# A decoder trunk with routed experts: the slot table made by one-hot matmuls on the chip instead of scattered to DRAM and read back

## The chip, the cores and the metric

The program runs on the 8 NeuronCores of one Trainium2 chip. Each core takes 2048 of the 16384 tokens and runs the same program; no core waits for another. The metric is the device time of the slowest core, in microseconds (us). Engines: PE (TensorE), DVE (VectorE), ACT (ScalarE), POOL (GpSimd) and SP (SyncE, which here only issues DMAs). POOL's DMAs go through the software queue q0, SP's through the hardware queue q1.

## The reference

Two layers on x (2, 8192, 1024). Layer 0 mixes tokens by sliding-window attention, layer 1 by chunked gMLP gating. After each mixer comes a mixture of 32 experts (4 groups of 8):

```python
group_onehot = one_hot(top_k(softmax(t @ w_group_router + b), 1))
sel_logits = sum((t @ w_expert_router + b).reshape(-1, 4, 8) * group_onehot[:, :, None], axis=1)
top_vals, top_idx = top_k(sel_logits, 2)             # two experts a token
top_w = softmax(top_vals) * g_p
...
act = silu(gate) * up * combine                       # per expert, F = 256
y = y + act @ w_down
x = layer_norm(alpha * x + (1 + gate) * y)            # after each mixer and each expert layer
```

## The kernel before

**Stages.** A core's 2048 tokens are 16 tiles of 128 (`NT = 16`). In order: attention for 16 tiles with the routing of layer 0 beside it, experts of layer 0 (e = 0 to 31, up to 256 slots each), gMLP for 16 tiles with the routing of layer 1 beside it, experts of layer 1, a last combine and norm. Every engine runs its own in-order program, written out by hand (`pe_program`, `dve_program` and so on) and joined by semaphores (`wait_ge`, `then_inc`; `Signal.at` names the value). Nothing is reordered by a scheduler: the place of a line in its engine's loop is the place of the instruction. `take` gives PE the next PSUM bank of a small ring.

**Routing.** In the attention loop (t = 0 to 19) a tile is routed two turns later: each engine ends its turn with `route(0, t - 2)`; in the gMLP loop (four steps `cb` to a turn) `route(1, t - 2)` stands in step `cb == 2`. I write T for that second argument. PE's `logits(l, T)` makes a tile's 36 router logits. Tiles are routed in groups, `GROUPS = [(0, 4), (4, 4), (8, 4), (12, 3), (15, 1)]` (first tile, number). `route_turn(T)` gives a group its parts: "a" (DVE, the one-hot choice of two experts, `route_a`) at its last tile, "b" (PE, `counts`: cumulative counts by matmul) and "c" (DVE, `route_c`: each token's rank in its expert) one turn later, "w" (DVE, `route_w`: the two weights) two turns later. So "c" falls on T = 4, 8, 12, 15, 16, "w" on T = 5, 9, 13, 16, 17, and "a" on T = 3, 7, 11, 14, 15.

**The slot table.** `route_c` ends with seven small operations that turn expert and rank into an address `idx`. POOL's `put` then scatters the token numbers of a tile, 128 four-byte elements a DMA and two DMAs a tile, to `tab_d` in DRAM. After the last, SP loads 8192 entries back into `slots` (L2200), and DVE makes `slots[:, 64:128]` from them (L1694, L1696). POOL's `fetch(e)` gathers the token rows of expert e from `xh` by `slots` (L1999), two DMAs of 128 rows each. Between routing and experts stands a branch on `flag` (the dense path, if an expert has more than 256 tokens; not taken here): each engine waits for `flag`, loads it and jumps.

**Orders that the change touches.** On PE, in the attention loop, `queries`, `logits` and `route` end a turn, and the next begins with `job()` (L645) and `qkv(t + 1)` (L678). On DVE the same turn ends with `queries` (L1387), `stats` of tile t-1, `logits` (the copy L1457 out of PSUM), `neg_mean` (L1435) and `route`; the next begins with `rope` (L1370), which needs `qkv`. In the gMLP loop PE goes from `logits` straight to the next `gV` (L980). On POOL the loads of experts 2 and 3 of layer 0 (`load_expert`, L1914) stand behind the last `put`. After the branch the experts wait for weights: a slot of the ring of four is loaded again when `down(e)` has freed it.

## Time and profile before

| | |
|---|---|
| time, median of 3 runs | 1940.28 us (1930.14 to 2006.52) |
| the profiled execution | 1941.68 us, span 1940.6 us (core 5, the slowest) |
| spans of the cores | 1905.7 to 1940.6 us |
| attention with routing, to the flag | to about 520 us of the span |
| experts of layer 0 | from about 546 to 945 us |
| gMLP with routing, to the flag | to about 1500 us |
| experts of layer 1, then the last combine | from about 1537, last part to 1940 us |
| busy: PE, DVE, ACT, POOL | 64%, 62%, 33%, 28% of the span |

A time is that of the slowest core. The profile is one execution; times in it are microseconds from the span's start. The share of busy time is a mean over stages with different limits, so the stages are read one by one.

### The profile page before, as it was taken

Reading aid. Unit: us, or ns where it says so; the run is one execution under the profiler, and the core shown is the slowest. Engines: PE = TensorE matmul, PEld = TensorE weight load, DVE = VectorE, ACT = ScalarE, POOL = GpSimd, SP = SyncE. Lnnn points to the kernel's source line nnn. Section 1 sums busy time; section 2 is a strip of 40 time slices with the busy share of each in tenths; the row PEclk is TensorE's granted clock in tenths of the full one; section 3 lists DMA queues with packets and bytes.
Section 4 is the critical chain, followed back from the end, with each engine's and each line's share of the span. In section 5 each row is a group of like instructions: output and inputs, shape, how many; then the busy total and the mean of one; then the engine's idle time right before and its main releaser. Section 6 shows DMA issues by size and latency. Waiting matters only on the chain.

```text
span 1940.6 us, 26118 instructions; the slowest of 8 cores (1905.7 to 1940.6 us)
## 1 busy us (share of the span) xinstructions
PE 1249.1 (64%) x9655; PEld 768.3 (40%) x9655; DVE 1210.5 (62%) x2519; ACT 646.6 (33%) x1255; POOL 548.7 (28%) x642
## 2 busy tenths in 40 slices
PE   1578778886155654566078998989992275778700
PEld 1344444444044443444034544444441253555400
DVE  3356666767554663475177777677776265568679
ACT  1345555543121221122034444344541122222233
POOL 2141101112353443243101111311213253445335
PEclk9879898898577887789589999999996598889955
DMA  9989998937869999999986999999999679899996
GB/s 160 191 170 143 103 131 105 127 64 94 86 136 227 229 243 235 230 215 218 210 184 119 171 157 158 141 171 160 128 128 174 183 218 288 228 263 248 276 296 231
DMA packets 115207, 351.11 MB, mean 181 GB/s; under 512 B 33640, under 2 KB 33640, under 8 KB 110581
## 3 DMA queue, kind: packets, MB, share of 16 engines
q0 software_dynamic: 74064, 194.72, 63.1%
q1 hardware_dynamic: 41002, 154.56, 27.1%
q8 instruction: 82, 1.34, 0.3%
q14 instruction: 59, 0.48, 0.1%
HBM read 442.96 MB, written 154.28 MB: 308 GB/s over the span
## 4 chain that ended last, share of the span: by engine, by line
DMA 37%; DVE 28%; PE 26%; issue 5%; ACT 2%; POOL 1%; another core or an unknown queue 1%; SPq 0%; DVEq 0%; POOLq 0%; ACTq 0%
DMA sb_W<-moe_w 19%; PE bank L925 6%; PE bank L678 5%; DMA ys<-sb_hT,sb_slots 4%; DMA xd<-sb_hT 3%; DMA sb_hT<-xd 3%; DMA sb_W<-attn_w_qkvP 2%; PE bank L1028 2%; PE bank L939 2%; DVE sb_x L1853 2%; DVE sb_hT L1817 2%; PE bank L775 2%; PE bank L980 2%; PE bank L907 2%; DMA sb_slots<-tab 2%
## 5 line engine op out<-in xcount | busy, mean ns | idle before, releaser
L925 PE MATMUL bank<-sb_hT,sb_W 128*128 128x256 bf16 x1984 | 271.3, 297 | 182.7 <-DMA sb_W<-moe_w 182.6
L925 PEld LDWEIGHTS bank<-sb_hT,sb_W 128*128 128x128 bf16 x1984 | 204.8, 106 | 221.9 <-issue 182.0
L1662 DVE TENSOR_SCALAR sb_hT<-bank,sb_H 128x256 bf16<-128x256 f32 x256 | 126.7, 536 | 217.6 <-PE bank L907 209.8
L1214 ACT ACTIVATE sb_hT<-bank,sb_H 128x256 bf16<-128x256 f32 x256 | 130.4, 562 | 258.0 <-PE bank L907 246.0
L1878 POOL TENSOR_TENSOR sb_rstdt<-sb_mvt,sb_eps_t 128x1 f32<-128x1 f32 x48 | 8.9, 186 | 491.1 <-DVE sb_mvt L1431 491.1
L1224 ACT ACTIVATE sb_R<-bank 128x512 f32<-128x512 f32 x64 | 38.2, 597 | 289.2 <-PE bank L925 279.9
L1028 PE MATMUL bank<-sb_W,sb_Z 128*128 128x512 bf16 x512 | 130.7, 402 | 0.0
L980 PE MATMUL bank<-sb_x,sb_Z 128*128 128x512 bf16 x512 | 126.6, 392 | 6.4 <-DVE sb_cact_rep L1769 3.7
L1999 POOL DMA_INDIRECT sb_hT<-xh,sb_slots x64 | 68.1, 1065 | 192.4 <-PE bank L907 137.0
L991 PE MATMUL bank<-sb_x,sb_Z 128*128 128x512 bf16 x512 | 121.4, 380 | 0.0
L939 PE MATMUL bank<-sb_W,sb_R 128*128 128x512 bf16 x496 | 118.6, 381 | 0.0
L2009 POOL DMA_INDIRECT ys<-sb_hT,sb_slots x88 | 92.7, 1053 | 86.3 <-DVE sb_hT L1682 70.9
L1682 DVE TENSOR_TENSOR sb_hT<-bank,sb_gtbf 128x512 f32<-128x512 f32 x176 | 109.0, 681 | 9.0 <-DMA ys<-sb_hT,sb_slots 8.9
L678 PE MATMUL bank<-sb_W,sb_hT 128*128 128x512 bf16 x384 | 112.5, 446 | 0.0
L907 PE MATMUL bank<-sb_ident,sb_hT 128*128 128x128 bf16 x512 | 47.4, 238 | 89.0 <-DMA sb_hT<-xh,sb_slots 76.6
L1143 ACT ACTIVATE sb_xnb<-sb_hT,sb_nmr,sb_rstdt 128x1024 bf16<-128x1024 f32 x24 | 29.8, 1240 | 194.9 <-DVE sb_nmr L1435 188.9
L1761 DVE BATCH_NORM_STATS2 sb_Z<-sb_hT 128x6 f32<-128x512 f32 x64 | 44.4, 694 | 75.7 <-ACT sb_hT L1241 72.4
L1370 DVE TENSOR_TENSOR sb_tA<-sb_qk,sb_cosT 128x640 f32<-128x640 f32 (+1 forms) x34 | 27.5, 808 | 82.0 <-PE bank L724 58.1
L907 PEld LDWEIGHTS bank<-sb_ident,sb_hT 128*128 128x128 bf16 x512 | 38.1, 107 | 102.0 <-issue 77.6
L1931 POOL DMA_INDIRECT tab<-sb_tokid,sb_idx x64 | 65.6, 1026 | 44.0 <-DVE sb_idx L1535 23.8
L1670 DVE TENSOR_TENSOR sb_R<-sb_R,bank 128x512 bf16<-128x512 f32 x64 | 43.9, 685 | 50.5 <-PE bank L925 33.2
L980 PEld LDWEIGHTS bank<-sb_x,sb_Z 128*128 128x128 bf16 x512 | 49.5, 100 | 65.2 <-issue 10.4
(276 smaller groups left out, 2780.5 us busy)
## 6 DMA issues: line engine op xcount, KB each, us to landing
...
sb_x<-xin SPq DMA_DIRECT2D x16, 512.0 KB, 12.2
...
```

The lines of the kernel that those rows point to most:

```text
L678: pe(pe.queue.matmul(banks[nb][:], hsrc[:, k, :], Wqkv[:, k, nb * 512:(nb + 1) * 512], start=(k == 0), stop=False))
L907: ins = pe(pe.queue.matmul(banks[b2][:, k2 * 256 + j * 128:k2 * 256 + (j + 1) * 128], hrow[e % 4][:, j, k * 128:(k + 1) * 128], ident[:], ...
L925: ins = pe(pe.queue.matmul(banks[b][:, f * 256:(f + 1) * 256], wgu[:, k, fc:fc + 128], hTe[i][:, k, :], start=(k == 0), stop=(k == 7)))
L939: ins = pe(pe.queue.matmul(banks[b][:], actx[e % 2][:, c, j * 128:(j + 1) * 128], wdn[:, c, nb * 512:(nb + 1) * 512], start=(c == 0), stop ...
L980: pe(pe.queue.matmul(banks[b][:], hTg[t % 3][:, k, :], win[cb][:, k, :], start=(k == 0), stop=False))
L991: pe(pe.queue.matmul(banks[b][:], hTg[t % 3][:, k, :], win[4 + cb][:, k, :], start=(k == 0), stop=False))
L1028: ins = pe(pe.queue.matmul(banks[OB[nb]][:], gatedT[i % 2][:, j, :], wo2[cb][:, j, nb * 512:(nb + 1) * 512], start=(cb == 0 and j == 0), s ...
L1214: ins = act(act.queue.activation(out=hTe[e % 2][:, k, :], in_=banks[0][:, k2 * 256:(k2 + 1) * 256], func=AF.Identity, scale=H1[haff][:, k: ...
L1662: ins = dve(dve.queue.tensor_scalar(out=hTe[e % 2][:, k, :], in0=banks[1][:, k2 * 256:(k2 + 1) * 256], scalar1=H1[haff_i][:, k:k + 1], sca ...
L1682: dve(dve.queue.tensor_tensor(out=y[:, j, nb * 512:(nb + 1) * 512], in0=banks[4 + 2 * j + nb][:], in1=gtbf[:, nb * 512:(nb + 1) * 512], op ...
L1999: pool(pool.queue.indirect_dma_start(out=hrow[e % 4][:, j, :], out_offset=None, in_=xh_d, in_offset=bass.IndirectOffsetOnAxis(ap=slots[:, ...
L2009: pool(pool.queue.indirect_dma_start(out=ys_d, out_offset=bass.IndirectOffsetOnAxis(ap=slots[:, 2 * e + j:2 * e + j + 1], axis=0), in_=ysb ...
```

## The change

The scatter, the table in DRAM, its loading back and `tokid`, `idx` and the `trash` addresses go. DVE makes, for each tile u and each of its two choices k, three one-hot or scaled one-hot rows (`hot_of`: 128, 64 and 64 elements, bf16, out of a loaded `iota`); PE multiplies them (`table`: two matmuls of 128 columns) to the tile's part of the table; DVE adds it to `tabf`. After the last tile, `slots_of` (six DVE operations) makes both halves of `slots`. Ranks lose three small operations of `route_c`. `HOT_AT` sets the turn: tiles 0 to 7 one a turn at T = 4 to 11, 8 and 9 at T = 12, 10 and 11 at T = 13, 12 and 13 at T = 15, 14 and 15 at T = 16. POOL's gather waits for `slots` as before. Two of the three zeroings of `hrow` in layer 1 stand earlier, in the gMLP loop.

```diff
+        HOT_AT = {}
+        for g, (t0, n) in enumerate(GROUPS):
+            for j in range(n):
+                HOT_AT[t0 + j] = t0 + n + (j if g < 2 else j // 2)
...
 # pe_program
+            def table(l, u):
+                b = take("tab", l, u)
+                pe.wait_ge(*dve_route.at("hot", l, u))
+                for k in range(2):
+                    ins = pe(pe.queue.matmul(banks[b][:, 0:128], hotP[u % 2][:, k, :],
+                                    hotV[u % 2][:, k].rearrange("p h c -> p (h c)"), start=(k == 0), stop=(k == 1)))
+                ins.then_inc(*pe_route.next("tab", l, u))
+                freed[b] = (dve_route.at("tab", l, u),)
...
             def route(l, t):
                 for part, g in route_turn(t):
                     if part == "b":
                         counts(l, g)
+                for u in hot_turn(t):
+                    table(l, u)
...
 # dve_program, route_c
-                link(dve(dve.queue.scalar_tensor_tensor(out=hi_, in0=rk_, scalar=64.0, in1=hi_, op0=ALU.mult, op1=ALU.add)))
-                link(dve(dve.queue.tensor_tensor(out=hi_, in0=hi_, in1=tr, op=ALU.subtract)))
-                link(dve(dve.queue.tensor_tensor(out=hi_, in0=hi_, in1=v12[:, :, ts], op=ALU.mult)))
-                tell(dve(dve.queue.tensor_tensor(out=ix[:, :, ts], in0=hi_, in1=tr, op=ALU.add)), dve_route, l, g, "idx")
+                link(dve(dve.queue.tensor_scalar(out=hi_, in0=rk_, scalar1=128.0, scalar2=None, op0=ALU.is_ge)))
+                dve(dve.queue.scalar_tensor_tensor(out=place2[:, :, 0:n], in0=hi_, scalar=-128.0, in1=rk_, op0=ALU.mult, op1=ALU.add))
+                link(dve(dve.queue.scalar_tensor_tensor(out=cell2[:, :, 0:n], in0=eb_, scalar=1.0 / 128.0, in1=hi_, op0=ALU.mult, op1=ALU.add)))
...
+            def hot_of(l, u):
+                j = u - GROUPS[GROUP_OF[u]][0]
...
+                for k in range(2):
+                    dve(dve.queue.tensor_scalar(out=hotP[u % 2][:, k, :], in0=iota[:], scalar1=place2[:, k, j:j + 1], scalar2=None,
+                                      op0=ALU.is_equal))
+                    dve(dve.queue.tensor_scalar(out=hotV[u % 2][:, k, 0, :], in0=iota[:, 0:64], scalar1=cell2[:, k, j:j + 1], scalar2=lane,
+                                      op0=ALU.is_equal, op1=ALU.mult))
+                    ins = dve(dve.queue.tensor_scalar(out=hotV[u % 2][:, k, 1, :], in0=iota[:, 0:64], scalar1=cell2[:, k, j:j + 1],
+                                            scalar2=float(k * NT + u + 1), op0=ALU.is_equal, op1=ALU.mult))
+                ins.then_inc(*dve_route.next("hot", l, u))
...
+                if "c" in parts:
+                    for u in hot_turn(t):
+                        if GROUP_OF[u] < parts["c"]:
+                            hot_of(l, u)
+                    route_c(l, parts["c"])
+                for u in hot_turn(t):
+                    if "c" not in parts or GROUP_OF[u] == parts["c"]:
+                        hot_of(l, u)
+                if "a" in parts:
+                    route_a(l, parts["a"])
+                for u in hot_turn(t):
+                    table(l, u)
+                if NT - 1 in hot_turn(t):
+                    slots_of(l)
...
 # pool_program
-                put(0, t - 2)
...
 # sp_program, experts
-                sp.wait_ge(*tab_put.at(l, NT - 1, 1))
...
-                sp(sp.queue.dma_start(out=slots[:, 0:64], in_=tab_d[l][0:8192, :].rearrange("(p n) o -> p (n o)", p=128)
```

**Where the instructions stand, PE, attention loop, end of the turn of T = 8 and start of the next.** Before (L800, L801: logits; L808, L809: counts; L645: job; L678: qkv):

```order
433 L699 MATMUL bank<-sb_ident,sb_rot 128x128 x8
434 L800 MATMUL bank<-sb_wr,sb_xnb 128x36 x8
435 L801 MATMUL bank<-sb_brr,sb_onesrow 128x36
436 L808 MATMUL bank<-sb_maskb,sb_utm 128x128
437 L809 MATMUL bank<-sb_maskb,sb_onesm 128x128
438 L645 MATMUL bank<-sb_cact_rep,sb_A 128x1 x16
439 L678 MATMUL bank<-sb_W,sb_hT 128x512 x8
```

The same place of the changed kernel, whose lines are numbered 17 higher here (L834 is `table`):

```order
437 L716 MATMUL bank<-sb_ident,sb_rot 128x128 x8
438 L817 MATMUL bank<-sb_wr,sb_xnb 128x36 x8
439 L818 MATMUL bank<-sb_brr,sb_onesrow 128x36
440 L825 MATMUL bank<-sb_maskb,sb_utm 128x128
441 L826 MATMUL bank<-sb_maskb,sb_onesm 128x128
442 L834 MATMUL bank<-sb_R 128x128 x2
443 L662 MATMUL bank<-sb_cact_rep,sb_A 128x1 x16
444 L695 MATMUL bank<-sb_W,sb_hT 128x512 x8
```

The two matmuls of `table`, with their wait for DVE, stand ahead of the job and the projection of the next tile. In the gMLP loop they stand in the same way between the logits and the next `gV`.

**DVE, attention loop, the turn of T = 13 in the changed kernel** (L1485: copy of the logits; L1463: `neg_mean`; L1530 to L1536: `route_w`; L1570 to L1574: `hot_of`; L1584: the addition to `tabf`):

```order
709 L1485 COPY sb_R<-bank 128x36
710 L1463 SCALAR_TENSOR_TENSOR sb_nmr<-sb_mvt,sb_rstdt 128x1
711 L1530 TENSOR_REDUCE sb_R<-sb_R 128x4
...
717 L1536 TENSOR_TENSOR sb_wsel<-sb_R 128x2x4
718 L1570 TENSOR_SCALAR sb_R<-sb_iota,sb_R 128x128
719 L1572 TENSOR_SCALAR sb_R<-sb_iota,sb_R,sb_rconst 128x64
720 L1574 TENSOR_SCALAR sb_R<-sb_iota,sb_R 128x64
...
730 L1584 TENSOR_TENSOR sb_slots<-sb_slots,bank 128x128 x2
731 L1451 TENSOR_SCALAR sb_xnb<-bank,sb_H_1 128x128 x4
```

What PE waits for (row 729 and its like at each T) stands behind the statistics, the logits copy, `neg_mean` and the parts "w" and "c" of that turn, and ahead of part "a".

**POOL, end of the attention loop.** Before (L1878, L1879: the inverse deviation of tiles 14 and 15; L1931: scatter; L1914: loads of experts 2 and 3):

```order
90 L1878 TENSOR_TENSOR sb_rstdt<-sb_mvt,sb_eps_t 128x1
91 L1879 TENSOR_TENSOR sb_rstdt<-sb_rstdt,sb_mhalf 128x1
92 L1931 DMA tab<-sb_tokid,sb_idx 12288x1 x4
93 L1878 TENSOR_TENSOR sb_rstdt<-sb_mvt,sb_eps_t 128x1
94 L1879 TENSOR_TENSOR sb_rstdt<-sb_rstdt,sb_mhalf 128x1
95 L1931 DMA tab<-sb_tokid,sb_idx 12288x1 x12
```

Changed:

```order
83 L1936 TENSOR_TENSOR sb_rstdt<-sb_mvt,sb_eps_t 128x1
84 L1937 TENSOR_TENSOR sb_rstdt<-sb_rstdt,sb_mhalf 128x1
85 L1936 TENSOR_TENSOR sb_rstdt<-sb_mvt,sb_eps_t 128x1
86 L1937 TENSOR_TENSOR sb_rstdt<-sb_rstdt,sb_mhalf 128x1
87 L1972 DMA sb_W<-moe_w 128x3x2048 x2
88 L2347 TENSOR_LOAD sb_flag
```

The loads of experts 2 and 3 (row 87) stood behind twelve scatters and now stand behind tile 15's inverse deviation.

## Rows read from the trace of the kernel before

**Rows 1.** The page's part 4: the chain that ended last, by engine.
```profile
DMA 37%; DVE 28%; PE 26%; issue 5%; ACT 2%; POOL 1%; another core or an unknown queue 1%; SPq 0%; DVEq 0%; POOLq 0%; ACTq 0%
```

**Rows 2.** Windows, gMLP before T = 4: bounds, length, busy us (count) of PE, PEld, DVE, ACT, POOL; clock; DMA.
```profile
1040.00:1152.00 112.00, 110.08 (x669) 56.87 (x668) 83.31 (x151) 54.47 (x109) 16.08 (x31) 1.00 0.95 160
```

**Rows 3.** Timeline, attention loop around T = 10: start, duration, instruction.
```profile
416.82 0.54 PE L645 MATMUL bank<-sb_cact_rep,sb_A 128*128 128x1 bf16 x16 [2.07 <-DVE sb_gtbm L1387]
...
418.81 0.20 DVE L1457 COPY sb_R<-bank 128x36 f32<-128x36 f32 x1
...
419.66 0.16 DVE L1435 SCALAR_TENSOR_TENSOR sb_nmr<-sb_mvt,sb_rstdt 128x1 f32<-128x1 f32 x1 [0.65 <-POOL sb_rstdt L1879]
...
425.56 0.83 DVE L1370 TENSOR_TENSOR sb_tA<-sb_qk,sb_cosT 128x640 f32<-128x640 f32 x1 [5.47 <-PE bank L724]
```

**Rows 4.** Timeline, gMLP loop, PE and DVE at T = 4 and T = 5.
```profile
1184.57 1.89 PE L980 MATMUL bank<-sb_x,sb_Z 128*128 128x512 bf16 x8
...
1187.39 0.20 DVE L1457 COPY sb_R<-bank 128x36 f32<-128x36 f32 x1
1187.69 0.19 DVE L1519 TENSOR_TENSOR sb_R<-bank,sb_rb 128x32 f32<-128x32 f32 x1
...
1192.25 0.17 DVE L1535 TENSOR_TENSOR sb_idx<-sb_R,sb_rconst 128x8 int32<-128x8 f32 x1
...
1220.61 0.17 DVE L1502 TENSOR_REDUCE sb_R<-sb_R 128x4 f32<-128x16 f32 x1
...
1221.73 0.17 DVE L1508 TENSOR_TENSOR sb_wsel<-sb_R 128x8 f32<-128x8 f32 x1
```

**Rows 5.** Timeline, DVE operations of 96 and 128 elements.
```profile
1479.95 0.43 DVE L1488 TENSOR_TENSOR sb_R<-sb_R 128x96 bf16<-128x96 f32 x2
...
1483.50 1.37 DVE L1423 TENSOR_SCALAR sb_gtbm<-bank,sb_H 128x128 bf16<-128x128 f32 x4 [2.47 <-PE bank L787]
```

**Rows 6.** Groups of PE's instructions, 1152 to 1436 us: busy, mean ns, idle before and releaser.
```profile
L1005 PE MATMUL bank<-sb_Z,sb_R 128*128 128x256 bf16 x72 | 18.6, 283 | 20.0 <-DVE sb_R L1777 20.0
L1014 PE MATMUL bank<-sb_ident,sb_cact_rep 128*128 128x128 bf16 x144 | 14.9, 230 | 9.4 <-DVE sb_cact_rep L1769 9.4
```

**Rows 7.** Timeline, PE, the same eight matmuls in two turns of gMLP.
```profile
1189.11 1.89 PE L1028 MATMUL bank<-sb_W,sb_Z 128*128 128x512 bf16 x8
...
1238.65 0.37 PE L1005 MATMUL bank<-sb_Z,sb_R 128*128 128x256 bf16 x1 [4.68 <-DVE sb_R L1777]
...
1239.88 3.62 PE L1028 MATMUL bank<-sb_W,sb_Z 128*128 128x512 bf16 x8
```

**Rows 8.** The chain of waits, attention loop after T = 4: start, us, what.
```profile
267.94 21.93 DMA sb_fmb<-post_ln_bT
```

**Rows 9.** The chain of waits, between routing and experts, both layers.
```profile
523.98 10.70 DMA sb_slots<-tab
...
537.60 8.67 DMA sb_hT<-xh,sb_slots
...
1512.10 19.22 DMA sb_slots<-tab
...
1534.23 2.18 DMA sb_hT<-xh,sb_slots
```

**Rows 10.** Timeline around the branch, both layers.
```profile
519.35 0.15 DVE L1538 TENSOR_SCALAR sb_flag<-sb_R 128x1 int32<-128x1 f32 x1
...
521.82 1.62 POOL L1914 DMA_DIRECT2D sb_W<-moe_w  x2
...
1500.10 0.15 DVE L1538 TENSOR_SCALAR sb_flag<-sb_R 128x1 int32<-128x1 f32 x1
...
1511.35 1.76 DVE L1688 MEMSET sb_R<- 128x2048 bf16 x1 [9.80 <-issue]
```

**Rows 11.** Windows, end of layer 0's routing and the wait for its experts; columns as in rows 2.
```profile
510.00:522.00 12.00, 0.24 (x2) 0.13 (x2) 7.44 (x42) 0.21 (x1) 6.00 (x7) 0.50 0.45 39
522.00:547.00 25.00, 0.32 (x4) 0.35 (x5) 2.49 (x4) 1.28 (x1) 9.55 (x10) 0.50 0.95 155
```

122 lines of the change are left out of this document (56 added, 66 removed).

## The prediction

> **What bounds the kernel now.** I read the chain of waits first. It runs through DMA, DVE and PE in nearly equal parts [rows 1], so no engine bounds the whole, and the stages must be read apart. The expert stages are the DMA part (weights by a ring of four slots). In the attention stage the chain goes round once a tile: PE's projection, DVE's rope and norms, PE's output projection, DVE's copy of the queries, PE's next projection. The timeline shows its two halves: at T = 10 PE starts its job at 416.82 us, right after DVE's copy frees the bank, and DVE, done with its own end of the turn, idles 5.47 us until the new projection lets rope start at 425.56 [rows 3]. In gMLP PE is the bound: 110.08 of 112 us busy [rows 2]. Then the two gaps between routing and experts: PE has nothing to do there while the table is scattered, read back and used. The read-back takes 10.70 us in layer 0 and 19.22 us in layer 1 [rows 9].
>
> **What goes: the table's way through DRAM.** Before, `slots` is complete at 523.98 + 10.70 + 0.5 = 535.2 us and at 1512.10 + 19.22 + 0.5 = 1531.8 us [rows 9]. In the changed kernel DVE has, ahead of the flag, three more tiles to make one-hot rows for (2.7 us by the price below) and two additions (0.7), less two times three small operations of 0.2 each (1.2): the flag comes 2.2 us later, at 521.7 and 1502.5 [rows 10]. Behind it come tile 15's rows (0.9), PE's two matmuls with their hand-overs (0.6), two additions (0.5) and six operations for `slots` (1.2): 3.2 us, so `slots` stands at about 524.9 and 1505.7, or 10 and 26 us earlier.
>
> What is late next? The branch, and the DMAs. In layer 1 DVE's first instruction behind the branch starts 11.1 us after the flag was made (1500.25 to 1511.35) [rows 10]; POOL jumps too, so its first gather can hardly come before 1502.5 + 10 = 1512.5 instead of 1533 (the second starts at 1534.23 [rows 9]). It then lands in a busy DMA: between 2.18 us (idle engines) and 8.67 us (behind weights) [rows 9], I take 6, so PE starts at 1519 to 1520 instead of 1536.7: **-16 us** (bounds -26 and -8). In layer 0 the loads of experts 2 and 3 were issued at 521.82 [rows 10], behind the last scatter, and kept the DMA engines 0.95 busy until 547, after they had been 0.45 busy from 510 to 522 [rows 11]; the rows of expert 0 landed at 546.3, with them. Now these loads go out some 25 us earlier and use the idle time, but make the branch slower. Gather at 527 to 532, landed by about 537: **-9 us** (bounds -16 and 0). The experts after it are paced by loads that wait for `down(e)`, so an earlier start should carry through. Sum of both: **-25 us**.
>
> The Trainium skill, "DMA: Bandwidth & Descriptors", section "Anatomy of one DMA — SWDGE (gpsimd) path", gives a DMA a fixed cost of about 2 us beside its bytes. By it, an estimate, a last scatter and a read-back would be worth 4 us a layer, and the gain 8 us in place of 25. The trace disagrees (10.70 and 19.22 us), and the trace decides.
>
> **What comes: one-hot rows on DVE.** No row shows these six operations. Two operations of 96 elements take 0.43 us together, four of 128 elements out of PSUM 1.37 us [rows 5]. From these: 0.2 us for one of 128 and 0.13 for one of 64, or **0.9 us** a tile; bounds 0.5 (if 16-bit data goes faster) and 1.7 (if each costs 0.28 to 0.34). I take 0.9, nearest to the pair in rows 5. POOL loses 64 scatters; nobody waits for their place except the loads already told.
>
> The Trainium skill, "VectorE: DVE Perf Modes", section "What auto-detection actually checks", says that a one-source operation whose 16-bit tensors both lie in SBUF takes four elements a cycle. By it the six would shrink towards the lower bound, an estimate of 0.5 us, and the forecast would fall by some 9 us; no run so far shows it.
>
> **What comes: PE waits for them.** This is the term that decides. PE's `table` stands ahead of the next tile's work, and PE runs in program order; it waits for `hot_of`, which DVE reaches only behind statistics, the logits copy, `neg_mean` and, on some turns, "c" or "w".
>
> Attention: before, PE goes on at 416.82 and DVE ends `neg_mean` at 419.82 [rows 3]: 3.0 us. The same distance at the nine turns T = 5 to 13 is 2.4 to 3.0, together 25.4. Each adds 0.1 + 0.9 + 0.35 (hand-over, rows, PE's two matmuls) = 1.35, together 12.2. Part "c" of four tiles runs 1187.69 to 1192.42, 4.7 us, less 0.6: 4.1; part "w" 1220.61 to 1221.90, 1.25 with its link [rows 4]. "c" at T = 8 and 12: 8.2; "w" at T = 5, 9, 13: 3.8; the second tile at T = 12 and 13: 2.2. Sum 51.8. T = 4 costs nothing, since the chain then waits 21.93 us for a small load [rows 8]. Nothing covers the rest: what PE does next is the projection for which DVE idles 5.47 us already, so DVE's idle time only grows. DVE's own additions, and part "a", lie in that idle time.
>
> gMLP: PE goes on at 1184.57, DVE ends the logits copy at 1187.59 [rows 4], 3.0 us again, since the residual and statistics after PE's last product come first. Ten turns, T = 4 to 13: 10 x (3.0 + 1.35) = 43.5; "c" three times 12.3, "w" three times 3.8, second tiles 2.2: 61.8. Here something is given back. Between 1152 and 1436 PE already waits 20.0 + 9.4 us for DVE at L1005 and L1014 [rows 6], because DVE falls behind at "a" and "c", or waits for tiles from DRAM. After a turn in which PE waited, DVE is level with it, so these waits should vanish but for 3.6 us ahead of T = 4: -25.8. What remains is 36.
>
> The clock: behind a wait of 4.68 us eight matmuls take 3.62 us in place of 1.89 [rows 7], the granted clock having gone from 2.4 to 1.2 GHz: +1.7 for a gap. Ten new gaps less four old ones: +10 in gMLP. In attention the first product after the job runs at the lower clock already in most turns: +5 for a longer stay. PE's waits are exposed for 51.8 + 5 = **+57 us** in attention and 36 + 10 = **+46 us** in gMLP.
>
> **Sum.** 57 + 46 - 25 = +78 us on the profiled execution's 1941.7: 2020. The median of the runs is 1.4 below it: **2018 us**, 4% slower.
>
> **The rivals.**
> *The table is the bound, PE's wait is hidden.* If DVE had the rows ready when PE comes, only the gaps between the stages would count: 1940 - 25 = 1915, down to 1900 with both gains at their bounds. The point from which it decides is DVE's lead over PE at the end of a turn; the rows show DVE 3.0 us behind at both places, before it has even begun. For it speaks only the length of the gaps. Chance 0.06.
> *The stages give back more.* The DMA engines are 0.95 busy in gMLP [rows 2], and a slower PE lets tiles and casts come earlier; DVE, level with PE, may save it waits in attention too. With half of the 103 us given back: 1940 + 52 - 25 = 1967. Against it: only two of PE's waits in gMLP go back to a DMA that landed late. Chance 0.11.
> *The clock stays low.* If each of the 19 gaps costs twice the 1.7 us, and attention runs its whole projection (25 matmuls) at 1.2 GHz, +30 to +40: 2050. For it speaks that the gaps are 4.4 to 9 us long, against the 4.68 of rows 7. Chance 0.12.
> *The change doesn't shorten the gaps.* If the branch or the gather behind weights takes all that the table gives, the -25 is about 0: 2043. Chance 0.06.
> The forecast has the rest, 0.65.
>
> **How the numbers follow.** The forecast's own bounds are the one-hot price (23 exposed tiles: -9 to +18), the clock (15 left out, or doubled), the give-back (10 to 40 in place of 25.8) and the gaps (-42 to -8). They do not all fall on one side: 1985 to 2045. The range that leaves out no more than 2 in 10 takes in most of the second and third rival: 1968 to 2048. A measurement of this kernel tells a change from none at about 2%, 1902 to 1979. Faster by more than that: 0.04 (part of the first rival). Within: 0.12 (its rest, and most of the second rival). Slower: 0.84.
>
> **What would show it.** In the changed profile PE should have a wait for DVE of 4 us or more, up to 9, ahead of L834 at T = 5 to 13 in both stages; rope's idle time should be longer by the same; L1033 and L1042 (old L1005, L1014) should wait for almost nothing; the matmuls behind each wait should come in pairs of lengths as in rows 7. The period of a tile should grow from 23 to 27 us in attention and from 27 to some 32 in gMLP. In the gaps, `slots` should stand 3 us behind the flag and the first gather should follow the jump. Wrong would make it: one-hot rows well under 0.5 us, a PE that was waiting for something else at that place anyway, or gaps that shrink by 40 us or more.

## The result, and the profile after

The changed kernel takes 2006.22 us, median of 5 runs (1990.38 to 2072.61), against 1940.28 for the kernel before: a ratio of 1.031, 95% interval 1.026 to 1.036. The forecast was 2018. The profiled execution has a span of 2005.2 us on its slowest core, again core 5, against 1940.6. Every kernel here also has executions that are some per cent longer whatever its code; they count in the medians and not in the ratios, which is why 2006.22 / 1940.28 is more than 1.031.

A table tells where the 64.6 us arose. The marks are the start of PE's bias matmul of a tile's logits (L801 before, L818 after) and of the experts' gate and up matmuls (L925, L953), all in the timeline of core 5; the last column but one has the same differences in the mean of the eight cores. The last down matmul is taken at its start.

| stretch | before | after | difference | mean of 8 cores | forecast |
|---|---|---|---|---|---|
| start to logits of tile 4, attention | 262.5 | 268.1 | +5.6 | +1.3 | 0 |
| attention, logits of tile 4 to 15 | 240.3 | 291.7 | +51.4 | +51.1 | +57 |
| logits of tile 15 to first gate matmul, layer 0 | 48.1 | 31.0 | -17.1 | -14.6 | -9 |
| layer 0's experts, to layer 1's first logits | 519.9 | 516.4 | -3.5 | -0.7 | 0 |
| gMLP, first logits to those of tile 15 | 414.3 | 454.9 | +40.6 | +46.6 | +46 |
| logits of tile 15 to first gate matmul, layer 1 | 55.7 | 35.3 | -20.4 | -25.1 | -16 |
| layer 1's experts, to the last down matmul | 295.8 | 304.9 | +9.1 | -2.7 | 0 |
| rest | 103.9 | 102.9 | -1.0 | +0.5 | 0 |

The chain of waits has turned over: DMA was its largest part [rows 1], now PE is.

```profile
PE 38%; DVE 27%; DMA 27%; issue 4%; ACT 2%; POOL 1%; DVEq 0%; SPq 0%; another core or an unknown queue 0%; ACTq 0%; POOLq 0%
```

The groups of PE's instructions say what it stands in front of. First the attention loop, 290 to 532 us:

```profile
L695 PE MATMUL bank<-sb_W,sb_hT 128*128 128x512 bf16 x168 | 52.5, 469 | 0.0
L834 PE MATMUL bank<-sb_R 128*128 128x128 bf16 x18 | 3.6, 301 | 49.0 <-DVE sb_R L1574 49.0
```

and the gMLP, 1189 to 1497 us:

```profile
L1056 PE MATMUL bank<-sb_W,sb_Z 128*128 128x512 bf16 x288 | 69.1, 383 | 0.0
L1033 PE MATMUL bank<-sb_Z,sb_R 128*128 128x256 bf16 x72 | 18.0, 276 | 4.2 <-DVE sb_R L1832 4.2
L1042 PE MATMUL bank<-sb_ident,sb_cact_rep 128*128 128x128 bf16 x144 | 14.2, 222 | 2.2 <-DVE sb_cact_rep L1824 2.2
L834 PE MATMUL bank<-sb_R 128*128 128x128 bf16 x16 | 3.2, 300 | 44.4 <-DVE sb_R L1574 44.4
```

L834 is the table matmul. PE stood idle for 49.0 and 44.4 us ahead of it, each time until L1574, the last of the six one-hot operations. These windows end before the stages do; up to tile 15's logits (290 to 560 and 1189 to 1562 us) it is

```profile
L834 PE MATMUL bank<-sb_R 128*128 128x128 bf16 x22 | 4.3, 301 | 57.0 <-DVE sb_R L1574 57.0
L834 PE MATMUL bank<-sb_R 128*128 128x128 bf16 x24 | 4.7, 300 | 59.4 <-DVE sb_R L1574 59.4
```

In return the waits of [rows 6], 20.0 and 9.4 us, have shrunk to 4.2 and 2.2. The other side of the same thing is rope's idle time, DVE's groups from 290 to 532 us:

```profile
L1398 DVE TENSOR_TENSOR sb_tA<-sb_qk,sb_cosT 128x640 f32<-128x640 f32 x15 | 12.4, 825 | 48.0 <-PE bank L741 47.7
```

The same group in the kernel before had 22.0 us there, 21.1 of them for PE:

```profile
L1370 DVE TENSOR_TENSOR sb_tA<-sb_qk,sb_cosT 128x640 f32<-128x640 f32 x14 | 11.6, 825 | 22.0 <-PE bank L724 21.1 <-ACT sb_W L1115 0.6
```

One turn in full, attention at T = 10, in the timeline:

```profile
451.94 0.18 PE L818 MATMUL bank<-sb_brr,sb_onesrow 128*128 128x36 bf16 x1
...
453.35 1.29 DVE L1415 CAST sb_gtbm<-bank 128x512 bf16<-128x512 f32 x2
454.56 0.68 DVE L1457 BATCH_NORM_STATS2 sb_st<-sb_x 128x6 f32<-128x512 f32 x1
...
456.18 0.20 DVE L1485 COPY sb_R<-bank 128x36 f32<-128x36 f32 x1
...
457.02 0.16 DVE L1463 SCALAR_TENSOR_TENSOR sb_nmr<-sb_mvt,sb_rstdt 128x1 f32<-128x1 f32 x1 [0.64 <-POOL sb_rstdt L1937]
...
457.21 0.25 DVE L1570 TENSOR_SCALAR sb_R<-sb_iota,sb_R 128x128 bf16<-128x128 bf16 x1
457.38 0.30 DVE L1572 TENSOR_SCALAR sb_R<-sb_iota,sb_R,sb_rconst 128x64 bf16<-128x64 bf16 x1
457.59 0.23 DVE L1574 TENSOR_SCALAR sb_R<-sb_iota,sb_R 128x64 bf16<-128x64 bf16 x1
...
458.39 0.40 PE L834 MATMUL bank<-sb_R 128*128 128x128 bf16 x2 [6.26 <-DVE sb_R L1574]
...
459.05 3.57 PE L695 MATMUL bank<-sb_W,sb_hT 128*128 128x512 bf16 x8
...
462.83 1.89 PE L695 MATMUL bank<-sb_W,sb_hT 128*128 128x512 bf16 x8
```

PE is done with the logits at 452.12. DVE gets to this tile's one-hots only at 457.21, behind the queries' cast, the statistics, the logits copy and `neg_mean`, and PE stands for 6.26 us. The first eight matmuls behind the wait take 3.57 us, the next eight 1.89: the granted clock is 1.2 GHz over the first eight (a share of 0.50 from 459.05 to 462.60) and 2.4 over the next (1.00 from 462.90), the same pair of durations as in [rows 7].

At T = 4 of the gMLP DVE is in part "c" as well, and PE waits 8.17 us. These lines also give the price of the one-hots:

```profile
1228.87 0.16 DVE L1559 SCALAR_TENSOR_TENSOR sb_R<-sb_R 128x8 f32<-128x8 f32 x1
1229.06 0.25 DVE L1570 TENSOR_SCALAR sb_R<-sb_iota,sb_R 128x128 bf16<-128x128 bf16 x1
...
1229.95 0.23 DVE L1574 TENSOR_SCALAR sb_R<-sb_iota,sb_R 128x64 bf16<-128x64 bf16 x1
...
1230.24 0.39 PE L834 MATMUL bank<-sb_R 128*128 128x128 bf16 x2 [8.17 <-DVE sb_R L1574]
...
1230.43 3.62 PE L1008 MATMUL bank<-sb_x,sb_Z 128*128 128x512 bf16 x8
```

From 1229.06 to the last end at 1230.18 it is 1.12 us; where two tiles follow each other (572.39, 573.43) they are 1.04 apart.

Between routing and experts of layer 0 (flag, `slots`, first gather, first transposes):

```profile
575.53 0.15 DVE L1562 TENSOR_SCALAR sb_flag<-sb_R 128x1 int32<-128x1 f32 x1
...
578.60 0.23 DVE L1594 TENSOR_TENSOR sb_slots<-sb_R 128x64 int32<-128x64 f32 x1
...
579.95 1.12 POOL L2038 DMA_INDIRECT sb_hT<-xh,sb_slots  x1 [26.06 <-DVE sb_wsel L1536]
...
585.28 1.01 PE L935 MATMUL bank<-sb_ident,sb_hT 128*128 128x128 bf16 x8 [7.99 <-DMA sb_hT<-xh,sb_slots]
```

The flag, the branch and the first gather lie within 4.4 us. `slots`, for which the gather waits, stands 3.3 us behind the flag, and the gather goes out 1.1 us behind it. In place of the 10.70 us of read-back and 8.67 us of gather [rows 9] there are 5.3 us from the gather's issue to PE's start. The two loads of experts 2 and 3 were issued at 552.33 and had nearly landed: the DMA share is 0.99 up to the flag and 0.62 behind it, against 0.95 over the whole gap before [rows 11]:

```profile
560.00:575.70 15.70, 1.54 (x10) 0.53 (x8) 13.71 (x79) 0.21 (x1) 0.00 (x0) 0.50 0.99 170
575.70:585.00 9.30, 0.40 (x2) 0.13 (x2) 5.13 (x23) 1.28 (x1) 4.22 (x4) 0.50 0.62 117
```

### The profile page after: what moved, and what is told of

The parts are those of the page before. It is cut to its first block, busy times and chain, and to the rows that moved or that the text cites. A ratio compares the mean times of both kernels' runs of the same rounds, so it can differ in the third digit from the quotient of the medians.

```text
span 2005.2 us, 26416 instructions; the slowest of 8 cores (1959.5 to 2005.2 us)
## 1 busy us (share of the span) xinstructions
PE 1287.0 (64%) x9719; PEld 785.9 (39%) x9719; DVE 1249.6 (62%) x2718; ACT 647.8 (32%) x1255; POOL 483.2 (24%) x579
## 4 chain that ended last, share of the span: by engine, by line
PE 38%; DVE 27%; DMA 27%; issue 4%; ACT 2%; POOL 1%; DVEq 0%; SPq 0%; another core or an unknown queue 0%; ACTq 0%; POOLq 0%
DMA sb_W<-moe_w 19%; PE bank L953 7%; PE bank L695 5%; PE bank L1056 4%; PE bank L1008 4%; PE bank L1019 4%; PE bank L967 2%; DMA sb_W<-attn_w_qkvP 2%; PE bank L792 2%; DMA ys<-sb_hT,sb_slots 2%; DVE sb_x L1911 2%; PE bank L935 2%; DMA sb_A<-adaP 1%; DMA sb_hT<-xd 1%; DVE sb_hT L1872 1%
## 5 line engine op out<-in xcount | busy, mean ns | idle before, releaser
L953 PE MATMUL bank<-sb_hT,sb_W 128*128 128x256 bf16 x1984 | 275.4, 300 | 185.9 <-DMA sb_W<-moe_w 181.8
L953 PEld LDWEIGHTS bank<-sb_hT,sb_W 128*128 128x128 bf16 x1984 | 207.1, 107 | 226.4 <-issue 186.5
L1008 PE MATMUL bank<-sb_x,sb_Z 128*128 128x512 bf16 x512 | 140.9, 425 | 5.0 <-ACT sb_Z L1165 2.7
L1019 PE MATMUL bank<-sb_x,sb_Z 128*128 128x512 bf16 x512 | 125.0, 388 | 0.0
L1056 PE MATMUL bank<-sb_W,sb_Z 128*128 128x512 bf16 x512 | 123.7, 385 | 0.0
L695 PE MATMUL bank<-sb_W,sb_hT 128*128 128x512 bf16 x384 | 121.5, 474 | 0.0
L834 PE MATMUL bank<-sb_R 128*128 128x128 bf16 x64 | 12.6, 301 | 148.6 <-DVE sb_R L1574 148.6
L1816 DVE BATCH_NORM_STATS2 sb_Z<-sb_hT 128x6 f32<-128x512 f32 x64 | 44.4, 694 | 95.3 <-ACT sb_hT L1269 92.8
L1008 PEld LDWEIGHTS bank<-sb_x,sb_Z 128*128 128x128 bf16 x512 | 53.6, 108 | 71.5 <-issue 24.4
L1019 PEld LDWEIGHTS bank<-sb_x,sb_Z 128*128 128x128 bf16 x512 | 51.7, 101 | 64.9 <-issue 8.8
L1143 ACT ACTIVATE sb_W<-bank 128x512 bf16<-128x512 f32 x128 | 71.2, 617 | 12.0 <-PE bank L741 12.0
## 6 DMA issues: line engine op xcount, KB each, us to landing
sb_x<-xin SPq DMA_DIRECT2D x16, 512.0 KB, 11.1
```

Of the source, the lines that this page charges most:

```text
L695: pe(pe.queue.matmul(banks[nb][:], hsrc[:, k, :], Wqkv[:, k, nb * 512:(nb + 1) * 512], start=(k == 0), stop=False))
L953: ins = pe(pe.queue.matmul(banks[b][:, f * 256:(f + 1) * 256], wgu[:, k, fc:fc + 128], hTe[i][:, k, :], start=(k == 0), stop=(k == 7)))
L1008: pe(pe.queue.matmul(banks[b][:], hTg[t % 3][:, k, :], win[cb][:, k, :], start=(k == 0), stop=False))
L1019: pe(pe.queue.matmul(banks[b][:], hTg[t % 3][:, k, :], win[4 + cb][:, k, :], start=(k == 0), stop=False))
L1056: ins = pe(pe.queue.matmul(banks[OB[nb]][:], gatedT[i % 2][:, j, :], wo2[cb][:, j, nb * 512:(nb + 1) * 512], start=(cb == 0 and j == 0), s ...
L1143: act(act.queue.activation(out=PT[g % 2][:, blk, :], in_=banks[4 + blk][:], func=AF.Exp, scale=0.125)).then_inc(*act_at.next("PT", t, g, blk))
```

## The experiments

Eleven kernels in twelve runs, on three chips. The kernel before took 1942.66 beside four of them (wait alone, a turn later, one layer alone), 1956.92 beside four more (rows twice, loads late, tiles 12 and 13) and 1944 to 1946 us beside the last four; ratios are to these. The stages are measured as in the table, on each run's slowest core: attention from tile 4's logits to tile 15's, gMLP from tile 3's, the gaps as in the table.

| kernel | us | ratio (95%) | attention | gap 0 | gMLP | gap 1 |
|---|---|---|---|---|---|---|
| before | 1940.28 | 1 | 240.3 | 48.1 | 333.2 | 55.7 |
| changed | 2006.22 | 1.031 (1.026 to 1.036) | 291.7 | 31.0 | 373.9 | 35.3 |
| wait alone | 2034.23 | (profiled run: 2005.4) | 280.6 | 43.2 | 362.8 | 47.9 |
| a turn later | 1916.42 | 0.985 (0.979 to 0.992) | 249.7 | 34.8 | 339.2 | 37.8 |
| the same, again | 1919.12 | 0.990 (0.985 to 0.994) | 246.1 | 32.8 | 341.4 | 36.6 |
| later in layer 0 only | 1957.48 | 1.007 (1.003 to 1.011) | 256.1 | 36.7 | 374.1 | 33.6 |
| later in layer 1 only | 1960.30 | 1.008 (1.004 to 1.011) | 291.2 | 31.0 | 341.5 | 37.6 |
| rows twice | 2043.34 | 1.044 (1.040 to 1.049) | 304.0 | 35.1 | 388.5 | 35.9 |
| later, rows twice | 1957.17 | 0.998 (0.994 to 1.002) | 262.0 | 38.3 | 352.2 | 40.3 |
| loads late | 2018.94 | 1.034 (1.028 to 1.039) | 290.3 | 45.4 | 373.8 | 37.4 |
| 12 and 13 later too | 1936.47 | 0.990 (0.986 to 0.994) | 247.6 | 38.8 | 337.2 | 36.8 |
| GpSimd's one-hots | 1914.99 | 0.988 (0.983 to 0.992) | 240.8 | 49.0 | 332.3 | 39.6 |
| and gathers first | 1912.77 | 0.982 (0.978 to 0.987) | 247.5 | 31.4 | 332.0 | 42.4 |
| later, gathers first | 1919.19 | 0.988 (0.984 to 0.992) | 256.6 | 30.6 | 340.8 | 36.3 |

Runs with the table a turn later in attention and the rows made once on VectorE read 246.1 to 256.6 there, so differences of less than 10 us in that column mean little. The gMLP column is steadier: 337.2 to 341.5 over the five of the same kind. The mean of the eight cores of a profiled run is steadier still: these same runs have 249.7 to 250.8 us in attention and 339.2 to 339.8 in gMLP, the kernel before 239.9 and 328.0, the changed one 291.0 and 374.1.

**The wait alone.** Into the kernel before goes one marker of VectorE and PE's wait for it, in PE's and DVE's `route(l, t)`:

```
+                if t in SYNC:                                   # PE, behind the counts
+                    pe.wait_ge(*dve_route.at("sync", l, t))
...
+                if t in SYNC:                                   # DVE, behind "w" and "c", ahead of "a"
+                    dve(dve.queue.memset(R[:, 1880 + SYNC.index(t):1881 + SYNC.index(t)], 0.0)).then_inc(*dve_route.next("sync", l, t))
```

> The kernel before (its table goes over DRAM as ever), with one wait more for PE in each turn in which the changed kernel has table matmuls: for a memset of one column that VectorE does where the changed kernel makes its one-hots. No one-hots, no table matmuls, no additions. Theory 1: the wait costs what it costs in the changed kernel, less the one-hots themselves (1.04 us a tile, 12 to 14 us a layer): 53 - 14 in attention and 41 - 12 in the gMLP, less 8 that layer 1's experts take back, with the gaps of the kernel before: 1941 + 60 = about 2001 us, slower than the kernel before by 3%. Theory 2 (the added work on VectorE is the price, not the place of the wait): 1941 to 1955 us. Theory 3 (PE's stops lower the clock and the clock costs) gives the same as theory 1 in time, and shows in the granted clock of matmuls behind the stop.

The median is 2034.23 us over four runs between 2005.4 and 2067.2, so there is no ratio; the profiled run took 2005.4, near the 2001 expected. Its stages lengthen by 40.3 and 29.6 us (42.2 and 33.9 in the mean of the eight cores), without one one-hot row. The wait shows ahead of whatever PE does next, in attention (290 to 515 us)

```profile
L651 PE MATMUL bank<-sb_cact_rep,sb_A 128*128 128x1 bf16 x256 | 8.9, 164 | 43.2 <-DVE sb_R L1557 43.2
```

and behind it the projection runs as slowly as in the changed kernel (a mean of 479 ns a matmul, against 469 there and 445 before); the mean granted clock over attention is 0.82 of full speed, 0.80 in the changed kernel and 0.88 before. Theory 1 stands, theory 2 is out as the whole story. The changed kernel's stages are another 11.1 us longer each: 12 tiles' one-hots at 1.04 would be 12.5.

**The matmuls a turn later.** In the changed kernel PE's table matmuls and DVE's additions of tiles 0 to 11 move one turn back, behind the one-hots they read:

```
+        def tab_at(l, u):
+            return HOT_AT[u] + (1 if u < 12 and l in (0, 1) else 0)
...
-                for u in hot_turn(t):
+                for u in tab_turn(l, t):
                     table(l, u)
```

> The changed kernel, with the table matmuls of tiles 0 to 11 (and VectorE's addition of them) one turn later than the one-hots that they read, in both layers; tiles 12 to 15 as in the changed kernel, so that the table is complete at the same turn. The one-hots, the matmuls and the additions are the same in number. Theory 1, PE stands in its own queue in front of a table matmul until VectorE has come to the one-hots of that very turn: the one-hots are then made a turn ahead, PE's idle time in front of the table falls from 49.0 + 44.4 us to what tiles 12 to 15 have (some 8 us a layer), the gaps between routing and experts stay as short as in the changed kernel, and the time is 1941 - 39 (the two gaps) + 8 (given back in layer 1's experts) + some 5 for what is left = about 1915 us, 4.6% below the changed kernel and 1.3% below the kernel before. Theory 2, VectorE has no room for the 32 x (1.04 + 0.28) us = 42 us of added work, and PE waits for it wherever it reads: the idle time moves from the table to the next matmuls that wait for VectorE, and the time stays at 1980 to 2006 us. Theory 3, the mean clock is what costs: it would fall no less here, and the time stays above 1980 us.

It came to 1916.42 us where 1915 was expected, and to 1919.12 on a second occasion. That the number fits so well is in part luck: in the mean of the eight cores the stages stay 10.6 and 12.2 us above the kernel before, where some 5 in all were expected, the gaps shrink by 33 us where 39 were expected, and the spans are 16.6 us shorter where the sum had 26.

> The kernel with the table matmuls of tiles 0 to 11 one turn later, once more, as the pair of the kernel with GpSimd's one-hots on the same chip: 0.985 of the kernel before, as the first time.

The ratio to the kernel before is 0.985 and 0.990, a small gain, but both intervals lie below 1; against the changed kernel it is 4 to 4.5%. PE's idle time ahead of the table (L840 here) is gone from the gMLP, and the old waits of [rows 6] are back. Groups of PE's instructions, 1148 to 1487 us, only those that waited for DVE:

```profile
L1039 PE MATMUL bank<-sb_Z,sb_R 128*128 128x256 bf16 x84 | 20.9, 275 | 18.6 <-DVE sb_R L1842 18.6
L1048 PE MATMUL bank<-sb_ident,sb_cact_rep 128*128 128x128 bf16 x172 | 17.4, 225 | 18.1 <-DVE sb_cact_rep L1834 18.1
```

**In one layer alone.** The same edit with `l in (0,)` and with `l in (1,)`.

> The changed kernel with the table matmuls of tiles 0 to 11 one turn later in layer 0 only (attention). Theory 1 (PE's place in its own queue): attention gives back the 53 us that its last logits came late by, less some 5 for tiles 12 to 15, and the rest stays: 2006 - 48 = about 1958 us. Theory 2 (VectorE's added work is the price): 1995 to 2006 us.

> The changed kernel with the table matmuls of tiles 0 to 11 one turn later in layer 1 only (the gMLP). Theory 1: the gMLP gives back the 41 us that it took longer, less some 5 for tiles 12 to 15, and the idle time in front of the loops over the gate's matmuls (6.4 us in the changed kernel) goes back towards the 29.4 us of the kernel before: 2006 - 36 = about 1970 us. If the parts of theory 1 add up, the three kernels with a table a turn later stand at after - 48, after - 36 and after - 84. Theory 2: 1995 to 2006 us.

1957.48 and 1960.30 us, beside 1958 and 1970 expected. The stage that was edited goes back (256.1 and 341.5 us), the other one stays at 291.2 and 374.1, as in the changed kernel. By these medians, against the 2006.22 of the changed kernel's own occasion, the halves are worth 49 and 46 us, and together 95 where the kernel with both gains 90: they add up.

**The rows twice.** In the changed kernel, and in the one a turn later:

```
+                for again in range(2):
                     for k in range(2):
                         ...
+                    if again == 0:
+                        link(ins)
```

> The changed kernel, with the six one-hot operations of each tile done twice before PE is released (the second six write the same rows again, behind a wait of VectorE for the first six). Everything else is as in the changed kernel. Added: 1.04 us of operations and some 0.2 us for the wait, a tile. Theory 1: PE stands in front of the table matmuls while VectorE does this, so nearly all of it is on the path: 32 x 1.24 = 40 us, less some 5 for the first turn of attention, where VectorE was ahead: 2006 + 35 = about 2041 us. Theory 2, what PE waits for is not these operations but VectorE's work ahead of them alone, with slack behind: 2006 to 2015 us.

> The kernel with the table matmuls one turn later (1916 us), with the one-hot operations done twice in the same way. Theory 1: the same 1.24 us a tile are now covered for tiles 0 to 11 by the turn between the one-hots and their matmuls, and only those of the 8 tiles 12 to 15 of both layers are on the path: 1916 + 8 x 1.24 = 1926 us, a third or less of what the same edit adds to the changed kernel. Theory 2 (VectorE has no room for added work wherever it stands): 1916 + 35 = 1951 us.

In the changed kernel the ratio goes from 1.031 to 1.044, the stages lengthen by 12.3 and 14.6 us, layer 0's gap by 4.1 and layer 1's by 0.6. The second copy costs 1.16 us a tile with its link (462.82 to 463.98). The first theory held, though the ratios put the sum nearer 26 us than the 35 expected; the stages and gaps of the two traces add 31.6.

The second result is the one that I had wrong. A turn later, the same edit moves the ratio from 0.985 or 0.990 to 0.998: 16 to 25 us where 10 were expected. Its gMLP is 12.2 us above the mean of the five runs like it, 340.0, and 12 tiles by 1.16 us are 13.9: PE's turn of lead covers next to nothing of it. In attention it covers more: in the mean of the eight cores 8.1 us of the 13.9 show there, and 13.1 in gMLP. In gMLP the waits moved instead. Groups of PE's instructions in its gMLP, 1172 to 1524 us:

```profile
L1039 PE MATMUL bank<-sb_Z,sb_R 128*128 128x256 bf16 x84 | 21.5, 281 | 20.4 <-DVE sb_R L1845 20.4
L1048 PE MATMUL bank<-sb_ident,sb_cact_rep 128*128 128x128 bf16 x172 | 18.1, 232 | 28.7 <-DVE sb_cact_rep L1837 28.7
```

Against 18.6 and 18.1 without the second copy, that is 12.4 us more, about the stage's growth (10.6 against the second occasion, which has 20.4 and 18.1). So two things had been added by the change: a wait in the wrong place, some 30 to 40 us a stage, and work on an engine with little slack, 0.9 us for each us in gMLP and 0.6 in attention.

**GpSimd's one-hots.** The test of that: in the kernel a turn later the six operations of tiles 0 to 11 are issued by GpSimd, which waits for DVE's `cell2` and for PE's `table` of the tile two before; DVE waits, ahead of the next group's "c", for GpSimd's last rows.

```
-                pe.wait_ge(*dve_route.at("hot", l, u))
+                pe.wait_ge(*(pool_hot.at(l, u) if u < 12 else dve_route.at("hot", l, u)))
...
+                    if j == 0:
+                        pool.wait_ge(*dve_route.at(l, g, "cell"))
+                    if u >= 2:
+                        pool.wait_ge(*pe_route.at("tab", l, u - 2))
```

> The kernel with the table matmuls one turn later, with the six one-hot operations of tiles 0 to 11 issued by GpSimd instead of VectorE, in both layers (GpSimd stands idle three quarters of the span); tiles 12 to 15 stay on VectorE. The kernel with the rows done twice showed that 1.2 us a tile more on VectorE cost 12.3 us in attention and 12.9 us in the gMLP even with the matmuls a turn later. Theory 1, VectorE's time is the bound of each turn of these stages: 12 x 1.04 us less on it give back most of that in each layer, 8 to 12 us, and the time is 0.985 - 0.010 = 0.975 of the kernel before, some 1898 us on the first chip. Theory 2, PE's order is all, and VectorE has slack: the same time as the kernel with the matmuls a turn later, 0.985. Rival: GpSimd does these rows so much more slowly, or so late in its own queue, that PE waits in front of the table again: above 0.99.

The stages did about what theory 1 says: in the mean of the eight cores gMLP (tile 3's to tile 15's logits) takes 331.1 us and attention 243.0, 8.3 and 7.0 below the pair measured beside it and 3 above the kernel before. Yet the total, 0.988 where 0.975 was expected, can't be told from its pair's 0.990. GpSimd takes about twice as long over each operation (attention, 290 to 515 us; VectorE's means are 250, 295 and 234 ns), hidden in its idle time:

```profile
L2003 POOL TENSOR_SCALAR sb_R<-sb_iota,sb_R 128x128 bf16<-128x128 bf16 x22 | 13.3, 606 | 10.7 <-DVE sb_R L1568 9.9
L2005 POOL TENSOR_SCALAR sb_R<-sb_iota,sb_R,sb_rconst 128x64 bf16<-128x64 bf16 x22 | 12.6, 572 | 0.0
L2007 POOL TENSOR_SCALAR sb_R<-sb_iota,sb_R 128x64 bf16<-128x64 bf16 x22 | 11.0, 502 | 1.5
```

What the attention stage gave, the gap took: 49.0 us against 32.8, and 12.1 more in the mean of the eight cores. The first gather, issued at 528.65, let PE start only at 553.05:

```profile
553.05 1.01 PE L942 MATMUL bank<-sb_ident,sb_hT 128*128 128x128 bf16 x8 [27.05 <-DMA sb_hT<-xh,sb_slots]
```

GpSimd's own timeline has the reason. The loads of experts 0 and 1 (L1988 here) stand in its program behind the one-hots of tiles 8 and 9, for which it first waits for DVE:

```profile
476.41 0.62 POOL L2003 TENSOR_SCALAR sb_R<-sb_iota,sb_R 128x128 bf16<-128x128 bf16 x1 [4.95 <-DVE sb_R L1568]
...
483.70 1.61 POOL L1988 DMA_DIRECT2D sb_W<-moe_w  x2
...
500.04 1.61 POOL L1988 DMA_DIRECT2D sb_W<-moe_w  x2
```

They are issued 24.6 us ahead of the last logits, and the loads of experts 2 and 3 follow 16.3 us later. In the paired kernel it is 37.6 and 29.4 us (486.88, 516.25; logits at 524.49). The four loads so begin 13 us later against the stage, and the gap is 16 us longer: what I had taken off DVE's queue I had put ahead of a load in GpSimd's. That the loads under way hold the gather up is tried below; that the one-hots hold up the loads is read from this timeline alone.

**The loads and the gathers.** How much of the short gap hangs on the loads of experts 2 and 3 having landed? In the changed kernel they are moved behind the flag:

```
             pool.wait_ge(*pe_at.at("wo", NT - 1, 1))
+            pool.wait_ge(*dve_route.at(0, NG - 1, "flag"))
             load_expert(0, 2)
             load_expert(0, 3)
```

> The changed kernel, with POOL's loads of experts 2 and 3 of layer 0 issued behind its wait for the routing's flag instead of ahead of it, so that they are again just ahead of the first gathers, as they were in time in the kernel before. Theory 1: the gap between the last logits and the first gate matmul of layer 0 shrank from 48.1 to 31.0 us (and not to the 39 us forecast) because PE's delays in attention gave these two loads the time to land before the gathers: the gap goes back to 39 to 45 us, and the time rises by 8 to 14, to 2014 to 2020 us, unless layer 0's experts take it back. Theory 2: the gap shrank for the table's sake alone: 31 us, and 2006 us.

The gap is 45.4 us in place of 31.0. The loads go out at 574.07, the first gather at 577.99, and its rows come with theirs:

```profile
598.93 1.01 PE L935 MATMUL bank<-sb_ident,sb_hT 128*128 128x128 bf16 x8 [23.60 <-DMA sb_hT<-xh,sb_slots]
```

21 us from the gather's issue, against 5.3. The experts give none of it back: in the mean of the eight cores the gap is 13.3 us longer than in the changed kernel, and layer 0's experts take 519.6 us against 513.1. But the whole kernel's ratio, 1.034, doesn't stand clear of the changed kernel's 1.031, so whether these 14 us reach the end is open. The other way round, with the two loads behind the gathers of experts 0 to 2 (`load_expert(0, 2)` and `(0, 3)` after the three `fetch`), in the last two kernels:

> The kernel with GpSimd's one-hots, with the loads of experts 2 and 3 of layer 0 issued behind the gathers of experts 0 to 2 instead of at the end of attention. Theory 1: in its trace the stages are 12 to 17 us shorter than with VectorE's one-hots, and layer 0's gap gives this back, since the first gather takes 28.7 us from its issue to the first gate matmul, behind these two loads of 1.5 MB each, against 10.8 us in the changed kernel, where the loads had landed. With the gathers first this is some 9 to 15 us: 15 us less, of which experts 2 and 3 may want some back as their weights come later: 0.988 - 0.005 = 0.983 of the kernel before, between 0.980 and 0.986. Rival: the experts of layer 0 are bound by their loads (the share of the DMA engines is 0.99 there), so that loads that begin 13 us later push the end of the experts out by what the gap saves, or more: 0.988 to 0.995.

> The same move of the two loads behind the first gathers, in the kernel with the table matmuls one turn later (one-hots on VectorE). Its first gather takes 12.6 to 14.6 us to the first gate matmul, so there is less to be had: theory 1 says 0.985 to 0.988 of the kernel before, theory 2 (the loads bound the experts) 0.990 to 0.997.

With GpSimd's one-hots the first gather, issued at 531.75, now serves PE at 537.40:

```profile
537.40 1.01 PE L942 MATMUL bank<-sb_ident,sb_hT 128*128 128x128 bf16 x8 [8.29 <-DMA sb_hT<-xh,sb_slots]
```

The gap is back at 31.4 us. Over the eight cores the first gate matmul of layer 0 comes 16.0 us earlier in the mean (539.0 against 555.0), the last 8.5 us (902.1 against 910.6): the experts take back nearly half, as their loads come later. The time is 1912.77 us, ratio 0.982, the best of all, 0.5% below the same kernel without the move, though the intervals overlap. Without GpSimd's part the move gives 0.988 beside 0.990: nothing that can be told.

**Tiles 12 and 13 later too.** From the kernel a turn later, `u < 14` in place of `u < 12`, and PE's deferred tables ahead of its counts.

> The kernel with the table matmuls of tiles 0 to 11 one turn later, with those of tiles 12 and 13 a turn later too (in turn 16, ahead of that turn's count matmuls on PE); tiles 14 and 15 stay. Theory 1: PE's waits of 4.69 and 0.63 us in turn 15 of each layer go, and turn 16 carries 2 x (0.37 + 0.28) us more: 1916 - 2 x 4 = about 1908 us. Rival: VectorE, not PE, is what turn 16 ends with, so that PE's earlier end in turn 15 is given back there: 1916 to 1919 us.

0.990: no gain. PE's wait is there unchanged,

```profile
520.86 0.39 PE L840 MATMUL bank<-sb_R 128*128 128x128 bf16 x2 [4.68 <-DVE sb_R L1584]
521.89 0.39 PE L840 MATMUL bank<-sb_R 128*128 128x128 bf16 x2 [0.63 <-DVE sb_R L1584]
```

since on PE nothing lies between its turn 15 and its turn 16: a turn later is no time later there.

## Why the prediction held, and where it missed

**PE's wait decides.** Shown, from both sides: the wait put alone into the kernel before costs 40.3 + 29.6 us of stage, and taken out of the changed kernel (with the same one-hots, matmuls and additions) it gives back 40 to 41 us in attention and 34 to 35 in gMLP, in the mean of the eight cores of every run that has it. The rival in which the table bounds the kernel and the wait is hidden is out: that kernel exists, a turn later, and it takes 1916 us beside the 1915 which that rival forecast (with longer stages and shorter gaps than the rival had). Forecast for attention +57, measured +51.4, of it +2.5 at T = 4, where I had nothing; for the gMLP +46, measured +40.6 on core 5 and +46.6 in the mean of the eight cores.

**The sum of attention: a term put at nothing.** The waits from T = 5 to 13 come to 57.0 us and the table matmuls to 4.3, together 61.3 where the forecast had 51.8. Yet from tile 5's logits to tile 15's the stage grew by 48.8 only. "Nothing covers the rest" was wrong: some 13 us of PE's earlier waits went. The largest is the wait ahead of the job, which the table's wait now swallows (before and changed, from 290 us to tile 15's logits):

```profile
L645 PE MATMUL bank<-sb_cact_rep,sb_A 128*128 128x1 bf16 x256 | 8.8, 164 | 4.9 <-DVE sb_gtbm L1387 4.6
L662 PE MATMUL bank<-sb_cact_rep,sb_A 128*128 128x1 bf16 x272 | 9.8, 165 | 0.0
```

So the forecast for attention came near because a wait that was counted too small and a give-back that was not counted nearly cancel.

**Give-back in the gMLP.** Forecast 25.8 us, measured 29.4 less 6.4, or 23.0 ([rows 6] against L1033 and L1042); up to tile 15's logits the two groups had waited 31.0 us, which makes it 24.6. It also works backwards: when the wait goes, these waits are back at 18.6 + 18.1 us, and this is why undoing waits of 59.4 us brings only 34 to 35.

**The clock.** L695's mean is 469 ns against 445 for the same matmul before, over 168 of them: 4 us, where I had 5. In the gMLP L1008 rises from 382 to 432 ns over 286 (+14.3 us) and L1019 from 379 to 389 over 288 (+2.9), but L1056 falls from 416 to 383 (-9.5), since the old stops ahead of it are gone: 7.7 us, where I had 10. Over all of PE's work up to tile 15's logits its busy time grows by less, once the table matmuls are taken off: by 1.0 us in attention from T = 5 and by 4.5 in gMLP on core 5. The rival with twice the price is out.

**The sum of the gMLP.** PE's waits from T = 4 to 13, twelve tiles, add up to 59.4 us, and with the table matmuls (4.7) to 64, where 61.8 was forecast. In the mean of the eight cores the stage's growth is these 64.1 us, plus 8.6 by which PE's other work took longer, less 26.6 of waits that went: 46.1 from tile 3's logits to tile 15's, 46.6 from the first. Core 5 grew by 40.6 because it was the slow one already in the kernel before, with 333.2 us against a mean of 328.0 and PE 285.5 us busy against 280.8.

**The one-hots' price.** 1.04 us a tile, forecast 0.9, far from the lower bound of 0.5. The Trainium skill, "VectorE: DVE Perf Modes", section "What auto-detection actually checks", gives these operations four elements a cycle; by it I had put the six near 0.5, an estimate. The trace refutes the estimate and not the rate: from 128 to 64 elements the duration goes from 0.25 to 0.23 us (means of 250 and 234 ns), or to 0.30 with a second operand per row, so at this length the elements are hardly what is paid, and a rate could save little.

**The gaps: the step that was mis-sized.** "**-9 us**" and "**-16 us**" came out as -17.1 and -20.4 on core 5, or, by PE's first transposes as I had reckoned them, -18.4 and -20.4; in the mean of the eight cores as -14.6 and -25.1. Two things. First, the branch. I charged 10 us from the flag to the first gather, from the 11.1 us of [rows 10]; that row is DVE's own, and GpSimd's gather comes 4.4 us after the flag in both layers (575.53 to 579.95, and 1579.30 to 1583.68), 1.1 behind `slots`, so the branch costs GpSimd 4.4 us at most. Second, part of it belongs to the slower stages and not to the table: in the kernel with the wait alone the old read-back is still there, and its gaps are 43.2 and 47.9 us, 4.9 and 7.8 shorter than before (1.7 and 14.1 in the mean of the eight cores). With the stages at nearly their old speed (a turn later) the gaps are 13 to 15 and 18 to 19 us shorter than before (10 and 22 in the mean): layer 0's 9 was then near, and layer 1's 16 was too small. The late loads show the mechanism in layer 0: a gather that is issued while the experts' first loads are under way lands with them, 21 to 24 us later, and one that comes when they have landed takes 5.3. The change delayed the flag until it was so. Why layer 1's gap shrinks with slower stages was not tried.

The Trainium skill, "DMA: Bandwidth & Descriptors", section "Anatomy of one DMA — SWDGE (gpsimd) path", has a fixed cost of about 2 us for a DMA beside its bytes. By it, an estimate, the gaps would have given 8 us. They gave 37.5 on this core, and 31 to 34 with the stages at their old speed, so most of what was saved was not that cost. The 2.18 us of [rows 9] are near the rule; the first gather of the changed kernel takes 5.3 us from issue to PE's start where the DMA share had fallen to 0.62, and 9.5 in layer 1.

**Layer 1's experts.** They took 9.1 us more on core 5, where I had nothing. In the mean of the eight cores they took 2.7 less, so it is hardly the change's doing: from the first gate matmul of expert 2 to the last of all, the changed kernel's other cores take 262.9 to 271.6 us, the kernel before 263.4 to 277.6, but core 5 takes 289.1. The rows of cores 4 and 5 differ in one wait. Core 4:

```profile
L953 PE MATMUL bank<-sb_hT,sb_W x960: 269/273/421, 1618.3 to 1887.5; 128*128 128x256 bf16 x192
...
  DMA sb_W<-moe_w: 57.9, 7
```

Core 5, whose last expert came 10.5 us after core 4's though it began 9.4 us earlier:

```profile
L953 PE MATMUL bank<-sb_hT,sb_W x960: 269/273/421, 1608.9 to 1898.0; 128*128 128x256 bf16 x192
...
  DMA sb_W<-moe_w: 75.8, 7
```

The time is that of the slowest core, and one of eight had the weights of layer 1 late here (289.0 us on one core of the kernel later in layer 1 only). Which one, and why, was not tried. The next slowest core's span is 1993.4 us, 24 below the forecast where the slowest is 12 below. In the time of core 5 the stages give 92.0 us of the 103 forecast, the gaps -37.5 where -25 stood, and all the rest, put at nothing, +10.2, most of it the late weights: the number owes its last 10 us to luck.

**What the prediction did not see.** It counted DVE's added work only where PE stood waiting for it ("DVE's own additions, and part "a", lie in that idle time"). In the changed kernel the wait itself makes such idle time, and the sums above leave little room for more. For the kernel a turn later I expected the same cover, and the rows done twice refuted it.
